# Reordering the transition from the dense layer to the experts, with one low part on GpSimd

## The edit

Third row parts: from GpSimd to DVE, between other DVE work. The low part of expert half 2 (`DENSE + 2`, the next to last of those that are ready before the gather): from DVE after the routing to GpSimd, as soon as its high part is there. The last dense step makes its next low part before the `x2` sums rather than between them. ACT turns the last `x2` copies before the root and before the row parts, loads the root's table early, and makes the high part of expert half 3 after the first `xeT` copies. The logits are split 2 + 6 instead of 4 + 4 around the last transposes. PE seeds two of the four output banks twice, so it does six seed products instead of four. The first gather is made in three pieces (2, 2 and 4 channel tiles, in banks 4, 6 and 7) instead of two, and the first expert matmuls wait for each piece. The loop count is worked out after the first `xeT` parts and the low part of half 3, and the rank tables of the later rounds are made on GpSimd.

```diff
--- before.py
+++ after.py
...
@@ -287,9 +287,12 @@
-        def gathered_bank(b):
-            return ps[:, 6 + b, :].rearrange("p (c x s) -> p c x s", x=2, s=SLOTS)
+        FIRST_GATHER = ((0, 2, 4), (2, 4, 6), (4, 8, 7))
+        def first_gathered_view(piece):
+            c0, c1, bank = FIRST_GATHER[piece]
+            return ps[:, bank, 0:(c1 - c0) * 2 * SLOTS].rearrange("p (c x s) -> p c x s", x=2, s=SLOTS)
@@ -381,18 +384,6 @@
-            def z_third(g, t):
-                half_row = slice(g * 512, (g + 1) * 512)
-                pool.wait_ge(z_rest, 2 * g + t + 1)
-                pool.wait_ge(z_part1, 2 * g + t + 1)
-                nc.gpsimd.tensor_tensor(z_parts[:, 2, t, half_row], z_sb[:, t, half_row], z_parts[:, 1, t, half_row],
-                                        ALU.subtract).then_inc(z_part2, 1)
-            for g in range(2):
-                for t in range(TT):
-                    z_third(g, t)
             def three_parts(values, columns, done):
@@ -402,7 +393,11 @@
             scale, total, weight = R["scale"], R["total"], R["weight"]
+            pool.wait_ge(hi_made, DENSE + 3)
+            nc.gpsimd.tensor_tensor(expert_half(lo, DENSE + 2), raw_flat(expert_slot(1), 0),
+                                    expert_half(hi, DENSE + 2).bitcast(f32), ALU.subtract).then_inc(lo_made, 1)
             pool.wait_ge(member_made, 1)
+            pool.wait_ge(rank_made, 1)
             pool_link(nc.gpsimd.tensor_tensor(scale, R["member"], wide(rstd_t, E), ALU.mult))
@@ -415,6 +410,10 @@
             three_parts(total, lambda k: comb[:, :, :, k], comb_made)
+            for r in range(1, MAX_ROUNDS + 1):
+                ins = nc.gpsimd.tensor_scalar(rank_tab[:, :, r * PAIRS:(r + 1) * PAIRS, :], rank_tab[:, :, 0:PAIRS, :],
+                                              -float(SLOTS * r), None, ALU.add)
+            ins.then_inc(rounds_made, 1)
...
@@ -548,6 +547,11 @@
                                      ACT.Copy).then_inc(z_part1, 1)
+            def warm_root():
+                act.wait_ge(warm_used, 1)
+                nc.scalar.activation(stat[:, 23:24], stat[:, 23:24], ACT.Sqrt).then_inc(warm_used, 1)
@@ -570,9 +574,9 @@
                      F["out_x"] + 1: [ln_squares], F["out_x"] + 3: [branch_b_act], F["gate1"]: [branch_b_hi],
-                     F["gate1"] + 3: [rank_constants], F["w_o"]: [load_ffn_row],
+                     F["gate1"] + 3: [rank_constants], F["w_o"]: [load_ffn_row, warm_root],
                      F["w_o"] + 1: [lambda: z_first(0, 0), lambda: z_first(0, 1), lambda: x2_square(0, 0), lambda: x2_square(0, 1)],
-                     F["w_o"] + 2: [lambda: x2_turned(0), lambda: x2_turned(1), lambda: z_second(0, 0), lambda: z_second(0, 1)]}
+                     F["w_o"] + 2: [lambda: z_second(0, 0), lambda: z_second(0, 1), lambda: x2_turned(0), lambda: x2_turned(1)]}
             for n in range(DENSE):
@@ -637,15 +641,13 @@
             x2_square(1, 0)
-            act.wait_ge(warm_used, 1)
-            nc.scalar.activation(stat[:, 23:24], stat[:, 23:24], ACT.Sqrt).then_inc(warm_used, 1)
+            z_first(1, 0)
             x2_square(1, 1)
-            z_first(1, 0)
-            z_first(1, 1)
+            x2_turned(2)
+            x2_turned(3)
             act.wait_ge(meansq, 3)
             nc.scalar.activation(stat[:, 6:8], stat[:, 4:6], ACT.Sqrt).then_inc(root, 1)
-            x2_turned(2)
-            x2_turned(3)
+            z_first(1, 1)
             z_second(1, 0)
@@ -653,14 +655,13 @@
             nc.scalar.activation(R["diff"], R["diff"], ACT.Exp).then_inc(route_exp, 1)
+            nc.scalar.activation(ident_bf[:, :], ident, ACT.Copy).then_inc(ident_made, 1)
+            nc.scalar.activation(minus_ident[:, :], ident, ACT.Copy, scale=-1.0).then_inc(ident_made, 1)
+            for piece, (c0, c1, _) in enumerate(FIRST_GATHER):
+                act.wait_ge(first_gathered, piece + 1)
+                nc.scalar.activation(xeT[:, 0, c0:c1, :, 0:SLOTS], first_gathered_view(piece), ACT.Copy).then_inc(first_xeT_hi, 1)
             act.wait_ge(x2_made, 4)
             expert_hi(0, 0, 3)
-            nc.scalar.activation(ident_bf[:, :], ident, ACT.Copy).then_inc(ident_made, 1)
-            nc.scalar.activation(minus_ident[:, :], ident, ACT.Copy, scale=-1.0).then_inc(ident_made, 1)
-            act.wait_ge(first_gathered, 1)
-            nc.scalar.activation(xeT[:, 0, 0:4, :, 0:SLOTS], gathered_bank(0), ACT.Copy).then_inc(first_xeT_hi, 1)
-            act.wait_ge(gathered, 1)
-            nc.scalar.activation(xeT[:, 0, 4:8, :, 0:SLOTS], gathered_bank(1), ACT.Copy).then_inc(xeT_hi, 1)
@@ -943,6 +944,14 @@
                                         ALU.subtract).then_inc(z_rest, 1)
+            def z_third(g, t):
+                dve.wait_ge(z_rest, 2 * g + t + 1)
+                dve.wait_ge(z_part1, 2 * g + t + 1)
+                half_row = slice(g * 512, (g + 1) * 512)
+                nc.vector.tensor_tensor(z_parts[:, 2, t, half_row], z_sb[:, t, half_row], z_parts[:, 1, t, half_row],
+                                        ALU.subtract).then_inc(z_part2, 1)
@@ -1012,9 +1021,15 @@
                         if t == 0:
+                            if g == 1:
+                                dense_lo(n + 2)
                             dve.wait_ge(w_o_done, g + 1)
                         else:
-                            dense_lo(n + 2)
+                            if g == 0:
+                                dense_lo(n + 2)
+                            else:
+                                z_scaled(1, 0)
+                                z_third(0, 0)
                             dve.wait_ge(half_used, n + 1)
@@ -1049,16 +1064,16 @@
-            z_scaled(1, 0)
             z_scaled(1, 1)
+            z_remainder(1, 0)
             dve.wait_ge(sumsq, 8)
             link(nc.vector.tensor_reduce(stat[:, 8:10], stat[:, 0:4].rearrange("p (t g) -> p t g", g=2), AX.X, ALU.add))
             roots[0] += 1
             nc.vector.tensor_scalar(stat[:, 4:6], stat[:, 8:10], 1.0 / D, EPS, ALU.mult, ALU.add).then_inc(meansq, 1)
-            z_remainder(1, 0)
-            z_remainder(1, 1)
+            z_third(0, 1)
             dve.wait_ge(root, roots[0])
             link(nc.vector.reciprocal(stat[:, 20:22], stat[:, 6:8]))
+            z_remainder(1, 1)
...
@@ -1123,10 +1138,24 @@
             make_pick(0, slice(0, 1))
+            z_third(1, 0)
+            z_third(1, 1)
             make_pick(1, slice(1, 2))
             dve.wait_ge(route_exp, 2)
             link(nc.vector.tensor_scalar(w1, diff, 1.0, None, ALU.add))
             nc.vector.reciprocal(w1, w1).then_inc(inverses, 1)
+            def first_xeT_lo(piece):
+                c0, c1, _ = FIRST_GATHER[piece]
+                dve.wait_ge(first_xeT_hi, piece + 1)
+                nc.vector.tensor_tensor(xeT[:, 0, c0:c1, :, SLOTS:2 * SLOTS], first_gathered_view(piece),
+                                        xeT[:, 0, c0:c1, :, 0:SLOTS].bitcast(f32), ALU.subtract).then_inc(first_xeT_made, 1)
+            for piece in range(3):
+                first_xeT_lo(piece)
+            dve.wait_ge(lo_made, DENSE + 3)
+            expert_lo(0, 0, 3)
             link(nc.vector.tensor_reduce(stat[:, 12:13], ps[:, 5, 2 * PAIRS:3 * PAIRS], AX.X, ALU.max))
@@ -1134,18 +1163,6 @@
             nc.vector.tensor_scalar(loops[:, 0:1], stat[:, 13:14], float(TURNS - 1), None, ALU.add).then_inc(loops_made, 1)
-            dve.wait_ge(first_xeT_hi, 1)
-            nc.vector.tensor_tensor(xeT[:, 0, 0:4, :, SLOTS:2 * SLOTS], gathered_bank(0),
-                                    xeT[:, 0, 0:4, :, 0:SLOTS].bitcast(f32), ALU.subtract).then_inc(first_xeT_made, 1)
-            dve.wait_ge(xeT_hi, 1)
-            nc.vector.tensor_tensor(xeT[:, 0, 4:8, :, SLOTS:2 * SLOTS], gathered_bank(1),
-                                    xeT[:, 0, 4:8, :, 0:SLOTS].bitcast(f32), ALU.subtract).then_inc(xeT_made, 1)
-            expert_lo(0, 0, 2)
-            expert_lo(0, 0, 3)
-            for r in range(1, MAX_ROUNDS + 1):
-                ins = nc.vector.tensor_scalar(rank_tab[:, :, r * PAIRS:(r + 1) * PAIRS, :], rank_tab[:, :, 0:PAIRS, :],
-                                              -float(SLOTS * r), None, ALU.add)
-            link(ins)
@@ -1212,6 +1229,7 @@
             step(0, 1)
+            dve.wait_ge(rounds_made, 1)
             dve.wait_ge(loops_made, 1)
@@ -1359,18 +1377,18 @@
-            def logits(g):
-                if g == 0:
+            def logits(c0, c1):
+                if c0 == 0:
                     pe.wait_ge(wr_loaded, 16)
                     pe.wait_ge(att_lo, HEADS)
                     pe.wait_ge(zT_made, 2)
-                for c in range(4 * g, 4 * g + 4):
+                for c in range(c0, c1):
                     pe.wait_ge(zT_made, c + 1)
                     for t in range(TT):
                         last = mm(ps[:, LOGIT_BANK[t], 0:GROUPS + E], zT[:, c, t * P:(t + 1) * P], wr[:, c, :],
```

(51 more changed lines are left out.)

## What the kernel has to compute

```python
x = x + merged @ w_o[l]
z = rms_norm(x, ffn_norm_g[l])
g_logits = (z @ w_group).astype(jnp.float32) + b_group
g_p, g_sel = jnp.max(softmax(g_logits)), jnp.argmax(softmax(g_logits))
e_in_group = (z @ w_router + b_router) of the group g_sel
top_p, top_i = lax.top_k(softmax(e_in_group), 2)
combine = one_hot(top_i) * top_p / sum(top_p) * g_p
for e in range(N_EXPERTS):
    gate, up = jnp.split(z @ w_gate_up[e], 2, axis=-1)
    y = y + combine[..., e:e + 1] * ((jax.nn.silu(gate) * up) @ w_down[e])
return rms_norm(x + y, final_norm_g)
```

## Baseline

| what | value |
|---|---|
| time, median of 3 (lowest to highest) | 880.45 us (880.37 to 880.64) |
| the profiled execution: its time, its span | 880.85 us, 879.1 us |
| PE busy | 850.6 us (97%) |
| DVE busy | 788.4 us (90%) |
| ACT busy | 646.8 us (74%) |
| POOL busy | 21.9 us (2%) |
| chain of waits, by engine | PE 83%, DVE 12%, issue 2%, ACT 1%, DMA 1% |
| L1048, low part of an expert half, x142 | mean 2284 ns |
| L799, low part of a dense half, x62 | mean 2302 ns |
| L1464, expert matmul with a high part, x384 | mean 402 ns |
| PE's granted clock, 390 to 400 us | 0.88 |
| PE's granted clock, 400 to 470 us | 1.00 |

### Its profile

The page is one execution under the profiler, slowest core; times in us unless marked ns, Lnnn a source line. Parts: engine busy times, 40 slices in busy tenths (PEclk is TensorE's granted clock), DMA queues, the critical chain, the costliest instruction groups (busy, mean ns, idle before and its releaser), DMA issues.

```text
span 879.1 us, 14484 instructions
## 1 busy us (share of the span) xinstructions
PE 850.6 (97%) x5711; PEld 754.4 (86%) x5711; DVE 788.4 (90%) x776; ACT 646.8 (74%) x611; POOL 21.9 (2%) x30
## 2 busy tenths in 40 slices
PE   5999999999999999989999999999999999999996
PEld 5999999999889999867778888888888888888874
DVE  5448999999877776779999999999999999999996
ACT  6564424344553465476999999999999999999996
POOL 0110000000000000034000000000000000000000
PEclk9999999999999999989999999999999999999998
DMA  9943555444452359644999999999999999999961
GB/s 376 418 169 121 191 182 201 171 164 182 156 192 96 124 210 385 250 158 189 368 419 428 428 426 429 429 429 429 429 429 428 427 429 428 429 428 429 427 269 48
DMA packets 20151, 270.70 MB, mean 308 GB/s; under 512 B 2192, under 2 KB 2448, under 8 KB 3856
## 3 DMA queue, kind: packets, MB, share of 16 engines
q1 hardware_dynamic: 19552, 268.06, 74.8%
q10 hardware_dynamic: 560, 2.10, 0.7%
HBM read 269.10 MB, written 1.05 MB: 307 GB/s over the span
## 4 chain that ended last, share of the span: by engine, by line
PE 83%; DVE 12%; issue 2%; ACT 1%; DMA 1%; SPq 0%; DVEq 0%; ACTq 0%
PE ps L1464 24%; PE ps L1478 12%; PE ps L1283 9%; PE ps L1285 9%; PE ps L1284 9%; PE ps L1451 4%; PE ps L1488 3%; DVE lo L1048 3%; DVE lo L799 2%; DVE conv L886 2%; PE ps L1298 2%; PE ps L1300 2%; PE ps L1299 2%; PE ps L1563 2%; PE ps L1570 1%
## 5 line engine op out<-in xcount | busy, mean ns | idle before, releaser
L1048 DVE TENSOR_TENSOR lo<-raw,hi 128x2048 fp32r<-128x2048 f32 x142 | 319.2, 2284 | 1.2 <-ACT hi L636 1.2
L636 ACT ACTIVATE hi<-raw 128x2048 fp32r<-128x2048 f32 x141 | 264.8, 1914 | 20.0 <-PE ps L1464 19.9
L799 DVE TENSOR_TENSOR lo<-raw,hi 128x2048 fp32r<-128x2048 f32 x62 | 142.6, 2302 | 27.0 <-ACT hi L436 25.6
L1283 PE MATMUL ps<-inA,hi 128*128 128x256 f32 x576 | 164.3, 285 | 1.6 <-DVE lo L799 1.1
L436 ACT ACTIVATE hi<-raw 128x2048 fp32r<-128x2048 f32 x63 | 120.6, 1915 | 59.9 <-PE ps L1285 41.0
L1285 PE MATMUL ps<-inA,lo 128*128 128x256 f32 x576 | 163.0, 283 | 0.0
L1284 PE MATMUL ps<-inA,hi 128*128 128x256 f32 x576 | 163.0, 283 | 0.0
L1464 PE MATMUL ps<-hi,xeT 128*128 128x512 f32 x384 | 154.4, 402 | 1.3 <-issue 0.8
L1464 PE MATMUL ps<-lo,xeT 128*128 128x512 f32 x384 | 150.1, 391 | 0.0
L1283 PEld LDWEIGHTS ps<-inA,hi 128*128 128x128 f32 x576 | 110.5, 192 | 2.6 <-DVE lo L799 2.5
L1284 PEld LDWEIGHTS ps<-inA,hi 128*128 128x128 f32 x576 | 110.5, 192 | 0.1
(11 more groups left out here) (246 smaller groups left out, 1254.6 us busy)
## 6 DMA issues: line engine op xcount, KB each, us to landing
raw<-in_w_experts SPq DMA_DIRECT2D x96, 2048.0 KB, 11.7
raw<-in_w_dense SPq DMA_DIRECT2D x29, 2048.0 KB, 7.8
raw<-in_w_dense SPq DMA_DIRECT2D x2, 1024.0 KB, 8.1
x_sb<-in_x SPq DMA_DIRECT2D x1, 1024.0 KB, 4.9
mem_sb<-in_mem SPq DMA_DIRECT2D x1, 1024.0 KB, 15.5
x_again<-in_x ACTq DMA_DIRECT2D x1, 1024.0 KB, 5.0
ffn_row<-in_rows ACTq DMA_DIRECT2D x1, 512.0 KB, 7.6
raw<-in_rows SPq DMA_DIRECT2D x1, 512.0 KB, 3.6
```

The costliest lines, as they stand in the source:

```text
L636: nc.scalar.activation(expert_half(hi, N0), raw_flat(slot, k % 2), ACT.Copy).then_inc(hi_made, 1)
L799: nc.vector.tensor_tensor(conv_half(lo, N), raw_half(slot, h), conv_half(hi, N).bitcast(f32), ALU.subtract).then_inc(lo_made, 1)
L1048: nc.vector.tensor_tensor(expert_half(lo, N0), raw_flat(expert_slot(m), k % 2), expert_half(hi, N0).bitcast(f32), ALU.subtract).then_inc(l ...
L1283: mm(dst, w_hi[:, k, c * P:(c + 1) * P], acts[:, 0, k, :], start=(k == 0), stop=False)
```

## On the chip

The edit hardly moved the run time (+0.25%).

| | before | after |
|---|---|---|
| time, median of 9 (lowest to highest) | 880.64 us (880.37 to 882.62) | 883.32 us (882.31 to 883.47) |
| ratio to before, 95% interval | | 1.0025 (1.0017 to 1.0033) |
| span of the profiled execution | 879.1 us | 881.6 us |
| PE busy | 850.6 us | 850.8 us |
| DVE busy | 788.4 us | 791.5 us |

The change makes the kernel slower by 0.17 to 0.33%, which is 1.5 to 2.9 us; the medians differ by 2.68 us and the two profiled spans by 2.5 us. DVE is busy 3.1 us longer although the work moved on and off it nearly cancels: it lost a low part (2.28 us) and the rank tables (0.69 us) and took over four third row parts (0.68, 0.69 and, for the last two, 1.42 us). So some DVE instruction must have lasted longer than its work.

The account below looks back on a forecast made before the run. The prediction took PE to bound the experts' phase (83% of the chain of waits). The 3.3 us gained to the logits, against GpSimd's hold on the routing and a clock fall, summed to about 2.0 us slower: 882.5 us, range 876.6 to 884.6.

Parts of the forecast that it names:

- two opposed terms: Transition to the experts: reordering gains 3.3 us to the logits; the low part on GpSimd works against it.
- The reordering brings the logits 3.3 us earlier: Way to the logits: with x2 sum and copies earlier, DVE reads them at about 386.4 instead of 389.72, 3.3 us gained.
- GpSimd needs 4.5 us for 2048 columns: Low part of expert half 2 on GpSimd: estimated at 4.5 us, from 1.13 us for 512 columns.
- GpSimd starts when the high part ends, near 390.1, and ends at 394.7: During the routing: high part, after first exponential and later table load, ends near 390.1; GpSimd works until 394.7.
- The routing operations with two SBUF inputs wait for GpSimd: Routing on DVE: such operations and GpSimd's subtraction exclude each other, so they wait until GpSimd ends at 394.7.
- The gather starts 1.0 us later: First gather: 3.1 us remain from the second-choice comparison, so it starts near 398.0 instead of 397.01.
- A fall of PE's clock adds 1 to 2 us to the gather: First gather: PE has nothing after its six seeds; a fall of its granted clock would add 1 to 2 us.
- DVE is spared a low part, but the fourth high part: After the routing: DVE saves 2.28 us and four small operations, but the fourth high part comes 5.4 us after gather start.
- Sum: Whole kernel: all terms together make it about 2.0 us slower.
- The way to the other side: Routing: small operations pass beside GpSimd, the 3.3 us stay, 877.0 us; faster by over 0.2% was given 0.32.

## Review

### Why the prediction was right

It forecast 882.5 us, slower, by two opposed terms; the kernel took 883.32 us. The main cause of the slower time is the low part that GpSimd now makes during the routing. It reads SBUF for 4.50 us, and for 4.43 us of that DVE cannot do a comparison of the routing that otherwise takes 0.25 us. With only this low part put back on DVE, all the rest of the change kept, the kernel took 879.67 us, 3.65 us less, and was 0.11 to 0.30% faster than before; with only this part added to the kernel before it took 886.38 us.

- The reordering brings the logits 3.3 us earlier: 2.83 us, from 389.72 to 386.89 us, and not only for the reason given. The x2 copies that the reordering was to bring forward end 1.61 us earlier. The other 1.22 us come from PE's clock, which the forecast did not have in this term: before, PE stood for 1.59 us and the last logit products then ran at a granted clock of 0.50 (16 of them in 3.63 us); in the changed kernel it does not stand there and they ran at 1.00 (24 in 2.77 us). That the two add up to nearly 3.3 us is luck. The profile of the changed kernel also enters the transition late: the last dense low part but one starts at 373.97 instead of 373.23 us. That is scatter, since it starts between 373.21 and 373.97 us in five profiles of kernels that have the same order there. Counted from it the logits come 3.57 us earlier.
- GpSimd needs 4.5 us for 2048 columns: 4.50 us. The estimate was four times the 1.13 us of a 512-column one, taken where no DVE instruction stood beside it.
- GpSimd starts when the high part ends, near 390.1, and ends at 394.7: 390.91 to 395.41 us. The start is later by the later logits and because the table load (1.28 us) and the exponential end at 389.0, so the high part at 390.8.
- The routing operations with two SBUF inputs wait for GpSimd: shown. The clue before the change was a DVE subtraction that took 3.10 instead of 2.30 us beside a GpSimd one. The Trainium skill ("SBUF — State Buffer", Who interferes with whom) says that a DVE instruction with two SBUF inputs contends with a GpSimd one that reads SBUF, not with one that only writes, and that the loser waits for the whole instruction. The traces agree with each part: a comparison of the routing took 4.43 us beside GpSimd's subtraction in the changed kernel, another operation took 4.48 us beside it in the kernel before with only this part added, and the comparison took 0.25 us beside a GpSimd fill, which writes zeros and reads nothing. In both kernels GpSimd had started first (by 0.12 and 0.10 us) and DVE stood until it was done.
- The gather starts 1.0 us later: 1.35 us later, at 398.36 us. (GpSimd's forecast end at 394.7 and the 3.1 us behind it make 397.8, not the 398.0 that was written.)
- A fall of PE's clock adds 1 to 2 us to the gather: 4.57 us instead of 2.85, at a granted clock of 0.52 (the 1.2 GHz level) over 395 to 400 us, after PE had stood for 4.92 us. With twelve seed products instead of six, where the added ones only keep PE working over that time, the gather took 2.85 us and the kernel 881.42 us: this term is worth 1.9 us, near the upper end of what was named. The reason given for it, that PE has nothing to do, was too simple: with the low part back on DVE, PE stood only 0.74 us there and the clock still fell (gather 4.48 us).
- DVE is spared a low part, but the fourth high part (that of half 3) comes 5.4 us after the gather begins, so its low part is not early either: half right. It began 5.10 us after the gather did (403.46 us), and DVE waited 1.18 us for it. But the gather ended 3.07 us later than before and this low part only 2.06 us later, so 1.0 us of the 2.28 us came back; the loop count, now behind it, took 0.5 us of that away again.
- Sum: 2.0 us were forecast, 1.5 to 2.9 measured (medians 2.68 us apart). A gather that starts 1.0 us later and takes 1 to 2 us longer ends 2.0 to 3.0 us later; the sum is the lowest of these, and the gather in fact ended 3.07 us later. Of DVE's saving, for which the sum holds no number, half a microsecond was left. These misses are small and partly cancel. The measured 0.25% lies just over the 0.2% that the forecast took as the border of slower, and its interval reaches to both sides of that border.

The way to the other side that was named, at 877.0 us (880.45 less 3.3 is 877.15), asked that the small operations pass beside GpSimd. They don't. Without the GpSimd low part the kernel took 879.67 us and not 877.0: DVE then makes the low part itself (2.37 us), and in the profiled execution the gather still met the low clock (4.48 us).

### What to carry to other kernels

Before moving work to GpSimd, look at what DVE does in the same time, not at how busy GpSimd is: here one GpSimd instruction that reads SBUF for 4.50 us held for 4.43 us a DVE operation with two SBUF inputs that takes 0.25 us alone, and a chain of small dependent operations on the critical path is the worst neighbour. In a trace the stop is found in the duration of an instruction, not in an idle time: compare an operation's usual time with that one row. And when PE's list runs empty ahead of a short critical burst of products, count what the lower clock would add to the burst; a few products that the result doesn't need can be cheaper, if they end before the burst may begin: six more made this kernel 1.9 us faster, sixteen more made it 7.0 us slower.

### What the runs showed that was not expected

- PE's clock can fall with hardly any idle time: with the low part back on DVE it stood 0.74 us and then 1.08 us, and the gather met the low clock (4.48 us); with GpSimd only filling two buffers with zeros it stood 1.31 us and 1.08 us and kept a clock of 1.00 (2.85 us). The Trainium skill ("TensorE: Matmul & The Clock Gate", What's actually happening) says that the window in which activity is watched runs freely and is not tied to the kernel's start; the two runs would fit that, but none of them shows the window. The time between PE's stop and the fall varied as well: about 1.3 us in the kernel before (stop at 384.39, 0.50 from about 385.65), about 3.1 us in the changed kernel (392.08, 395.16), and about 5.0 us in the kernel before with only the GpSimd low part added (394.92, 399.9). So the traces don't let one tell from the length of the pause alone which products meet the low clock, and a change that moves work by a few microseconds can win or lose over a microsecond by it, as the logits (1.2 us) and the gather (1.7 us) did here.
- A fill on GpSimd stopped a pair of DVE's TENSOR_SCALAR operations on 32 columns (0.95 instead of 0.38 us) and let those with two SBUF inputs pass.
- The contention also works backwards: beside DVE's back-to-back low parts, GpSimd's operations on 32 to 64 columns took 2.0 to 2.4 us instead of about 0.3, as one at most gets in between two low parts. Work on GpSimd that starts late in the transition is thus paid several times over.
- A seed product (128 x 512, f32) costs 0.87 us at the full clock: 19.13 us for 22 of them, in two passes each.
